# Moving the sample's feed-forward of a hybrid encoder layer into the first tile's, with slabs cast on load there

**Profile.** One profiled execution on the slowest core, in us unless ns is written; L12 is line 12 of the kernel. 1 busy time (PEld: TensorE's weight loads), 2 busy tenths in 40 slices (PEclk: granted clock), 3 DMA queues, 4 the chain that ended last, 5 costly groups with the idle time before them and its releaser, 6 DMA issues.

```text
span 1847.6 us, 38417 instructions; the slowest of 8 cores (1839.0 to 1847.6 us)
## 1 busy us (share of the span) xinstructions
PE 1692.1 (92%) x13446; PEld 981.6 (53%) x13649; DVE 971.5 (53%) x2637; ACT 817.6 (44%) x1532; POOL 96.5 (5%) x180
## 2 busy tenths in 40 slices
PE   1689968787999999999999999999999999999997
PEld 0345535665555555555555555555555555555443
DVE  4267565765555565555555555555555555543210
ACT  4568534544543354345434543454345433442210
POOL 2110011100000000000000000000000000000000
PEclk9999987788999999999999999999999999999998
DMA  9899685896223422342234223422342234224543
GB/s 193 187 204 219 152 140 178 156 223 194 104 107 128 169 103 103 127 165 103 102 128 164 101 106 127 165 103 103 127 170 104 104 126 160 92 92 143 183 154 122
DMA packets 49545, 260.09 MB, mean 141 GB/s; under 512 B 5712, under 2 KB 9712, under 8 KB 25680
## 3 DMA queue, kind: packets, MB, share of 16 engines
q1 hardware_dynamic: 25872, 172.79, 26.9%
q0 software_dynamic: 23488, 84.84, 20.4%
HBM read 260.99 MB, written 34.48 MB: 160 GB/s over the span
## 4 chain that ended last, share of the span: by engine, by line
PE 78%; DMA 7%; DVE 5%; issue 4%; ACT 4%; POOL 1%; DVEq 0%; ACTq 0%; POOLq 0%; SPq 0%
PE psp L461 22%; PE psp L483 22%; PE psp L235 13%; PE psp L317 6%; PE psp L445 6%; DMA sb_h2T<-w_ada 2%; DMA wdn_s<-sb_fs 2%; DMA wdn_s<-sb_uT 2%; ACT sb_uT L615 1%; PE psp L413 1%; PE psp L435 1%; PE psp L425 1%; DVE sb_hT L948 1%; ACT sb_PmA L615 1%; ACT sb_Eo L615 1%
## 5 line engine op out<-in xcount | busy, mean ns | idle before, releaser
L461 PE MATMUL psp<-sb_h2T,sb_fs 128*128 128x512 bf16 x1972 | 463.7, 380 | 7.3 <-DMA sb_fs<-wup_s 3.0
L483 PE MATMUL psp<-sb_uT,sb_fs 128*128 128x512 bf16 x1975 | 461.0, 379 | 4.0 <-issue 0.2
L461 PEld LDWEIGHTS psp<-sb_h2T,sb_fs 128*128 128x128 bf16 x2048 | 193.2, 98 | 204.0 <-issue 5.4
L483 PEld LDWEIGHTS psp<-sb_uT,sb_fs 128*128 128x128 bf16 x2048 | 193.4, 98 | 201.2
L615 ACT ACTIVATE sb_uT<-psp 128x512 bf16<-128x512 f32 x288 | 172.1, 597 | 248.8 <-PE psp L461 235.6
L953 DVE SCALAR_TENSOR_TENSOR sb_xr<-psp,sb_modT,sb_xr 128x128 f32<-128x128 f32 (+1 forms) x320 | 119.9, 425 | 276.5 <-PE psp L445 148.7
L235 PE MATMUL psp<-sb_win,sb_hT 128*128 128x512 bf16 (+3 forms) x1018 | 230.6, 367 | 3.7 <-issue 1.4
L943 DVE TENSOR_TENSOR sb_uT<-sb_uT 128x512 bf16<-128x512 bf16 x256 | 108.2, 423 | 212.8 <-ACT sb_uT L615 212.5
L235 PEld LDWEIGHTS psp<-sb_win,sb_hT 128*128 128x128 bf16 (+1 forms) x1056 | 105.3, 101 | 107.3 <-issue 11.3
L615 ACT ACTIVATE sb_sq<-sb_xr 128x1024 f32<-128x1024 f32 x48 | 99.0, 2062 | 117.1 <-DVE sb_rs L963 90.1
L317 PE MATMUL psp<-sb_hT,sb_win 128*128 128x128 bf16 (+1 forms) x2112 | 128.1, 219 | 0.7 <-DVE sb_G L943 0.5
(11 more groups left out here) (214 smaller groups left out, 1765.3 us busy)
## 6 DMA issues: line engine op xcount, KB each, us to landing
sb_fs<-wup_s SPq DMA_DIRECT2D x64, 1024.0 KB, 4.8
sb_fs<-wdn_s SPq DMA_DIRECT2D x64, 1024.0 KB, 5.1
sb_xr<-xp SPq DMA_DIRECT2D x8, 2048.0 KB, 13.9
sb_xb<-xmb SPq DMA_DIRECT2D x32, 512.0 KB, 6.5
ym<-sb_xr POOLq DMA_DIRECT2D x64, 256.0 KB, 4.4
sb_xr<-xm POOLq DMA_DIRECT2D x12, 1024.0 KB, 7.4
sb_fs<-w_ada POOLq DMA_DIRECT2D x24, 256.0 KB, 21.6
sb_h2T<-w_ada POOLq DMA_DIRECT2D x24, 256.0 KB, 27.1
```

The lines of the kernel that those rows point to most:

```text
L461: i = e.matmul(pb, lhsT=fs[q % 2][:, kc, (s % 4) * 128:(s % 4 + 1) * 128], rhs=h2T[u % 2][:, kc, :], start=(kc == 0), stop=(kc == KC - 1))
L483: i = e.matmul(pb, lhsT=w[:, j, :], rhs=uT[:, j, :], start=(j == 0), stop=(j == 31))
```

**Starting point.**

- time, three runs (us): 1851.38 median, 1847.43 to 2135.89
- span of the profiled execution, slowest core: 1847.6 us (cores 1839.0 to 1847.6)
- TensorE busy: 1692.1 us (92%)
- VectorE, ScalarE busy: 971.5, 817.6 us
- granted TensorE clock, mean: 0.968
- up and down projections of the tiles, busy: 463.7 and 461.0 us
- 60 to 273 us (prompt part and block 0): TensorE busy 180.33 us, clock 0.93, DMA share 0.86
- 100 to 120, 120 to 140, 140 to 160, 160 to 180 us: DMA share 1.07, 1.04, 1.04, 1.06
- 273 to 320 us (block 1 and part of 2): TensorE busy 38.35 us, clock 0.74, DMA share 0.68
- 669 to 855 us (a whole tile): TensorE busy 183.15 us, clock 1.00, DMA share 0.35

**Reference program.**

```python
def trunk_layer(x, c, mixers, w_ada, ...):
    sh1, sc1, ga1, sh2, sc2, ga2 = ada_modulation(c, w_ada, b_ada, x.dtype)   # SiLU(c) @ w_ada (1024 x 6144) + b
    h = rmsnorm(x, g_norm1) * (1 + sc1) + sh1
    z = h @ w_in                                   # q, k, v, gates of mLSTM; q, k, v of windowed attention
    ...
    x = x + ga1 * (concat(mlstm_out, attn_out) @ w_out)
    h2 = rmsnorm(x, g_norm2) * (1 + sc2) + sh2
    u = jnp.square(jax.nn.relu(h2 @ w_up))         # 1024 x 4096
    x = x + ga2 * (u @ w_down)                     # 4096 x 1024
    return x, state

xp, st_p = trunk_layer(xp, c_prompt, prompt_mixers, *weights)   # 4 sequences of 8192 tokens
xs, st_s = trunk_layer(xs, c_sample, smix, *weights)            # 8 sequences of 32 tokens, same weights
```

**Change tried.** The sample's groups move into the first tile's list: after every fourth up (down) slab group of tile 0 there is one sample group on the same slab. Tile 0's slabs are cast on load by the GpSimd queue into `fs[0]` and `fs[1]` and stored to scratch from there; the SyncE queue reads scratch only from tile 1 on. Modulation slabs 4 to 11 get other buffers and later places: 4 to 7 in prompt tiles 3, 4, 6 and 7, 8 to 11 in blocks 0 and 1.

```diff
-        wa = [fs[0], fs[1], h2T[0], h2T[1]]
+        wa = [fs[0], fs[1], h2T[0], h2T[1]] * 2 + [fs[0], fs[1], uT[:, 0:8, :], uT[:, 8:16, :]]
...
-        if NPT >= 8:
-            MODS = {1: [4], 2: [5], 3: [6], 4: [7], 5: [8], 6: [9, 10], 7: [11]}
...
+        MODS = {NPT - 5: [4], NPT - 4: [5], NPT - 2: [6], NPT - 1: [7]}
+        MODK = {0: [8, 9], 1: [10, 11]}
...
-        FL = [ffn_list() for u in range(NMT)]
-
-        FS = [("ups", s) for s in range(8)] + [("dns", s) for s in range(8)]
-        slot_s = [fs[0][:, :, :], fs[1][:, :, :], h2T[1][:, :, :]] + [uT[:, 8 * i:8 * i + 8, :] for i in range(3)]
...
+        def first_list():
+            out = []
+            for kind, s in ffn_list():
+                out.append((kind, s))
+                if s % 4 == 3:
+                    out.append(("ups" if kind == "up" else "dns", s // 4))
+            return out
+
+        FL = [first_list() if u == 0 else ffn_list() for u in range(NMT)]
 
         def ffn_upto(k, x, pos):
-            if 2 <= k <= 5:
-                n = 4 * (k - 2) + (x >= 9) + (x >= 11) + (x >= 12) + (x >= 14)
-                a = pos.get("s", 0)
-                pos["s"] = max(a, n)
-                return 0, FS[a:n]
...
         def slab_free(q):
             u, i = divmod(q, 16)
+            if u == 0:
+                return ("p_us", i + 1) if i < 8 else ("p_ds", i - 7)
...
+            def slab_in(q):
+                if q < 16:
+                    e.wait_ge(S("ld_ff%d" % (q % 2)), 16 * (q // 2 + 1))
+                else:
+                    e.wait_ge(S("ld_fs%d" % (q % 2)), 16 * (q // 2 - 7))
...
                 ffn(k, 11)
+                for j in MODK.get(k, []):
+                    mod(j)
...
-            for j in range(4, 8):
-                load_wa(j)
+            load_wa(4)
+            load_wa(5)
...
-            for j in range(8, 12):
+            for j in range(6, 10):
                 load_wa(j)
...
-            e.wait_ge(S("p_mod"), 12)
-            for q in range(3):
-                load_sl(q)
             e.wait_ge(S("p_pkv"), 1)
-            e.wait_ge(S("p_stp"), NPT)
-            for q in range(3, 6):
-                load_sl(q)
-            for q in range(6):
-                store_sl(q)
+            load_wa(10)
+            load_wa(11)
...
-            for q in range(6, 16):
-                nm, v = used_s(q - 6)
-                e.wait_ge(S(nm), v)
-                e.wait_ge(S("st_sl%d" % (q % 6)), 16 * (q // 6))
-                load_sl(q)
-                if q >= 9:
-                    store_sl(q - 3)
-            for q in range(13, 16):
-                store_sl(q)
+
+            def load_ff(q):
+                if q < 2:
+                    e.wait_ge(S("p_mod"), 9 + q)
+                else:
+                    nm, v = slab_free(q - 2)
+                    e.wait_ge(S(nm), v)
+                    e.wait_ge(S("st_ff%d" % (q % 2)), 16 * (q // 2))
+                src = wup_d[q] if q < 8 else wdn_d[q - 8].rearrange("p j n -> p (j n)").rearrange("p (a b) -> p a b", b=512)
+                e.dma_start(out=fs[q % 2][:], in_=src).then_inc(S("ld_ff%d" % (q % 2)), 16)
+
+            def store_ff(q):
+                dst = wup_s[q] if q < 8 else wdn_s[q - 8].rearrange("p j n -> p (j n)").rearrange("p (a b) -> p a b", b=512)
+                e.wait_ge(S("ld_ff%d" % (q % 2)), 16 * (q // 2 + 1))
+                e.dma_start(out=dst, in_=fs[q % 2][:]).then_inc(S("st_ff%d" % (q % 2)), 16)
+
+            load_ff(0)
+            load_ff(1)
+            store_ff(0)
+            store_ff(1)
+            for q in range(2, 16):
+                load_ff(q)
+                store_ff(q)
+                if q >= 10:
+                    store_y(0, q - 10)
```

More of the change, by code:

```diff
@@ L143, in build_program @@
         place = {}
-        if NPT >= 8:
-            MODS = {1: [4], 2: [5], 3: [6], 4: [7], 5: [8], 6: [9, 10], 7: [11]}
-        else:
-            MODS = {0: [4, 5, 6, 7], NPT - 1: [8, 9, 10, 11]}
+        MODS = {NPT - 5: [4], NPT - 4: [5], NPT - 2: [6], NPT - 1: [7]}
+        MODK = {0: [8, 9], 1: [10, 11]}
         def x2v(k):
@@ L165, in ffn_list @@
             return [("up", s) for s in range(32)] + [("dn", s) for s in range(32)]
-        FL = [ffn_list() for u in range(NMT)]
-        FS = [("ups", s) for s in range(8)] + [("dns", s) for s in range(8)]
-        slot_s = [fs[0][:, :, :], fs[1][:, :, :], h2T[1][:, :, :]] + [uT[:, 8 * i:8 * i + 8, :] for i in range(3)]
[L172 to L176, removed]
-        def ffn_upto(k, x, pos):
-            if 2 <= k <= 5:
-                n = 4 * (k - 2) + (x >= 9) + (x >= 11) + (x >= 12) + (x >= 14)
-                a = pos.get("s", 0)
-                pos["s"] = max(a, n)
-                return 0, FS[a:n]
+        def first_list():
[6 more added lines that the diff above has]
+        FL = [first_list() if u == 0 else ffn_list() for u in range(NMT)]
+        def ffn_upto(k, x, pos):
             u, q = divmod(k - 6, 4)
@@ L242, in mod @@
                     for kc in range(KC):
-                        i = e.matmul(pb[:, q * 2:q * 2 + 2], lhsT=wa[j % 4][:, kc, q * 128:(q + 1) * 128], rhs=siluT[:, kc, :], start=(kc == 0), stop=(kc == KC - 1))
+                        i = e.matmul(pb[:, q * 2:q * 2 + 2], lhsT=wa[j][:, kc, q * 128:(q + 1) * 128], rhs=siluT[:, kc, :], start=(kc == 0), stop=(kc == KC - 1))
                 i.then_inc(S("p_mod"), 1)
@@ L457, in ffn @@
                         if s % 4 == 0:
-                            e.wait_ge(S("ld_fs%d" % (q % 2)), 16 * (q // 2 + 1))
+                            slab_in(q)
                         pb = fring(("up", u, s), "a_re", 32 * u + s + 1)
@@ L465, in ffn @@
                             e.wait_ge(S("d_h2s"), 1)
-                        e.wait_ge(S("ld_sl%d" % (s % 6)), 16 * (s // 6 + 1))
                         pb = fring(("ups", s), "a_us", s + 1)
@@ L469, in ffn @@
                             for kc in range(KC):
-                                i = e.matmul(pb[:, m * TS:(m + 1) * TS], lhsT=slab_s(s)[:, kc, m * 128:(m + 1) * 128], rhs=h2s[:, kc, :], start=(kc == 0), stop=(kc == KC - 1))
+                                i = e.matmul(pb[:, m * TS:(m + 1) * TS], lhsT=fs[s % 2][:, kc, m * 128:(m + 1) * 128], rhs=h2s[:, kc, :], start=(kc == 0), stop=(kc == KC - 1))
                         i.then_inc(S("p_us"), 1)
@@ L488, in ffn @@
                             e.wait_ge(S("d_us"), 8)
-                        q = 8 + s
-                        e.wait_ge(S("ld_sl%d" % (q % 6)), 16 * (q // 6 + 1))
                         pb = fring(("dns", s), "d_ys", s + 1)
-                        w = slab_s(q).rearrange("p a b -> p (a b)").rearrange("p (j n) -> p j n", n=128)
+                        w = fs[s % 2].rearrange("p a b -> p (a b)").rearrange("p (j n) -> p j n", n=128)
                         for j in range(32):
@@ L810, in ffn @@
                             e.wait_ge(S("kv_outs"), 32)
[L811 to L814, removed]
+                            e.wait_ge(S("p_mod"), 12)
                         act(uT[:, s, :], bank(place[("up", u, s)]), AF.Relu, "a_re")
@@ L1228, in h2 @@
                 tl, b = divmod(k - 1, 4)
-                if b == 0 and tl == 1:
-                    e.wait_ge(S("p_ds"), 7)
-                    e.wait_ge(S("st_sl2"), 48)
+                if b == 0 and tl < 2:
+                    e.wait_ge(S("p_mod"), 8)
                 if b == 0 and tl >= 2:
@@ L1423, in vector_program @@
                 ffn(k, 11)
+                for j in MODK.get(k, []):
+                    mod_add(j)
                 if k == 0:
@@ L1465, in load_wa @@
                 for h in range(4):
-                    e.dma_start(out=wa[j % 4][:, 2 * h:2 * h + 2, :], in_=wada_d[j, :, 2 * h:2 * h + 2, :]).then_inc(S("ld_wa%d" % (j % 4)), 16)
+                    e.dma_start(out=wa[j][:, 2 * h:2 * h + 2, :], in_=wada_d[j, :, 2 * h:2 * h + 2, :]).then_inc(S("ld_wa%d" % (j % 4)), 16)
             e.wait_ge(S("ld_c"), 16 * NCONST)
@@ L1483, in gpsimd_program @@
             e.dma_start(out=wout[:], in_=wout_d).then_inc(S("ld_wout"), 16)
[L1485 to L1492, removed]
-            e.wait_ge(S("p_mod"), 12)
-            for q in range(3):
-                load_sl(q)
-            e.wait_ge(S("p_pkv"), 1)
-            e.wait_ge(S("p_stp"), NPT)
-            for q in range(3, 6):
-                load_sl(q)
-            for q in range(6):
-                store_sl(q)
+            e.wait_ge(S("p_pkv"), 1)
+            load_wa(10)
+            load_wa(11)
             e.dma_start(out=oks_d[0:128 - TS, :], in_=ck_d[TS:128, :]).then_inc(S("cc_out"), 16)
@@ L1513, in gpsimd_program, with store_y @@
             e.dma_start(out=ons_d, in_=nvec[:]).then_inc(S("st_outs"), 16)
-            for q in range(6, 16):
-                nm, v = used_s(q - 6)
-                e.wait_ge(S(nm), v)
-                e.wait_ge(S("st_sl%d" % (q % 6)), 16 * (q // 6))
-                load_sl(q)
-                if q >= 9:
-                    store_sl(q - 3)
```

(20 more changed lines are left out.)

**Estimate beforehand.** It took a chain through TensorE, ScalarE and VectorE to bound blocks 1 to 5, and TensorE from block 6. Sum: 1851 - 8 - 3 + 15 + 3 + 14 = 1872 us; likeliest 1868, range 1847 to 1895.

**After the run.** Slower: a run takes 1.4% more time than it did.

The changed kernel takes 1875.8 us (median of 4 runs, 1867.5 to 1879.8) against 1851.1 us: ratio 1.0137, 95% interval 1.0108 to 1.0167, some 25 us slower. Executions in which half of the chip ran at a clearly lower granted clock, as one of the kernel before did (2135.9 us), are left out of the ratios and ranges. The profiled execution spans 1873.0 us on its slowest core, core 0 (cores 1859.6 to 1873.0). Core 0 of the kernel before spans 1845.5 us, so the two traces of core 0 are set against one another, one execution of each.

What follows compares the result with a forecast made beforehand.

Steps and rivals of the forecast that it cites:

- The sample's groups: From block 6 on, where TensorE is full: 16 sample groups of 0.95 us are paid in full, 15 us.
- The shared PSUM banks: First tile's feed-forward: the group behind each sample group finds its bank's eviction only a microsecond old, 3 us in all.
- The slabs: First tile's cast loads: 13.5 us a slab against 12.6 us of use, about 1 us stall for each of 14, 14 us.
- Blocks 1 to 5: Slab traffic there delays block 6's first up projection from 433.0 to 441.09; all 8 us should go.
- The wait for a scratch slab: Before block 6's first up projection: 3.01 us, counted within the 8 us expected to go.
- The prompt part: DMA full between 100 and 180 us; two modulation slabs leave, two come later: an estimated 3 us gained.
- The gains of 11 us: Ahead of block 6: 8 us from blocks 1 to 5 and 3 us from the prompt part.
- the strongest way to the other side: Casts hide wholly, prompt part and blocks 1 to 5 give back 8 and 14 us: 1847 us; no own chance given.

**Why the prediction's total held and where its steps missed.**

**The main cause.** The change took the sample's feed-forward out of blocks where TensorE had idle time, and put it into blocks where it had none. Where they stood before, the sample's matmuls were free: with them cut to a few in the kernel before, the time stayed the same (ratio 1.0001, 0.9990 to 1.0012). Where they stand now they are paid. Call the time from block 6's q projection to block 10's, the four blocks that carry the first tile's feed-forward, tile 0: it took 185.6 us before on every core, and 205.2 to 215.4 us after. With 14 of its 16 cast loads taken out and the sample's groups on the six PSUM banks of the mixing, no longer on the two of the feed-forward, so that little but their matmuls is left of the change in tile 0, it took 200.7 us on every core, and the kernel was 0.74% slower (0.49 to 0.98%), near 14 of the 25 us. What stands on top of that is waits, for slabs and for PSUM banks, and matmuls at a lower clock behind them.

**The sample's groups, predicted 15 us as 16 groups of 0.95 us.** The mechanism was right: work put into full blocks is paid. That the size fits too is in part luck. The 0.95 us that the profile gives one group overlaps what follows by 0.15 us, so the groups alone cost 16 times 0.8 us, 12.8 us. The rest of the 15.1 us is mostly short waits (3.3 us in that tile against 1.5 before the change), which the prediction did not have.

**The shared PSUM banks, predicted 3 us in all, a little behind each group.** The total was near, the spread was not: with the cast loads out and the banks as in the change, tile 0 took 203.0 us, 2.3 us more than with the other banks, and TensorE of core 0 waited 4.5 us for VectorE, in two waits. Most of that is one wait in block 9. The feed-forward has two banks. A sample group between two groups of the tile takes the one, so the next group needs the bank just filled, and VectorE empties it only after its work on the next tile's normalised input. In the changed kernel, core 0, the last sample group before it and then the wait:

```profile
636.67 0.95 PE L491 MATMUL psp<-sb_uTs,sb_fs 128*128 128x32 bf16 x32
637.47 0.36 PE L339 MATMUL psp<-sb_lf,sb_cst 128*128 128x4 f32 x2
637.77 0.19 PE L340 MATMUL psp<-sb_ones_f,sb_lf 128*4 128x1 f32 x2
637.89 0.67 PE L419 MATMUL psp<-sb_vsw,sb_PmA 128*128 128x65 bf16 x16
641.89 3.57 PE L482 MATMUL psp<-sb_uT,sb_fs 128*128 128x512 bf16 x8 [3.34 <-DVE sb_xr L949]
```

and VectorE's timeline in that time, where the emptying of the bank (`sb_xr<-psp`) stands behind nine operations on `sb_h2T`:

```profile
637.09 1.22 DVE L939 TENSOR_TENSOR sb_h2T<-sb_xr,sb_rs 128x1024 bf16<-128x1024 f32 x1
638.42 2.67 DVE L944 TENSOR_SCALAR sb_h2T<-sb_h2T,sb_gam,sb_modT 128x512 bf16<-128x512 bf16 x8
641.01 0.74 DVE L949 SCALAR_TENSOR_TENSOR sb_xr<-psp,sb_modT,sb_xr 128x512 f32<-128x512 f32 x1
```

**The slabs, predicted 14 us as 1 us on each of 14.** The prediction had every load at 13.5 us, one behind the other, and so 1 us late for a slab that lasts 12.6 us. With 14 cast loads out tile 0 took 203.0 us on each core, with them 205.2 to 215.4: the slabs cost 2 us on the luckiest core, 6 us in the median and 12 us on the slowest, which sets the time. (In the whole time this hardly shows: with the cast loads out the kernel was 1.16% slower than before, with them 1.37%, and the intervals overlap.) So the total is near for the slowest core, but the way to it was not: the 14 loads of core 0 took 11.0 us on average, and only two more than 12.6 us. The predicted length came from a load of the kernel before that was called issued to an idle queue, at 328.09, landed at 340.05. Three more loads were issued before it landed:

```profile
331.53 0.54 POOL L1487 DMA_DIRECT2D sb_fs<-w_up  x1 [2.90 <-PE psp L470]
333.87 0.53 POOL L1487 DMA_DIRECT2D sb_h2T<-w_down  x1 [1.80 <-PE psp L470]
337.77 0.53 POOL L1487 DMA_DIRECT2D sb_uT<-w_down  x1 [3.37 <-PE psp L470]
```

The first load of tile 0, issued to an idle queue with no store beside it, took 9.4 us on core 0. What the slowest core paid is 7.4 us in four waits (5.7 us in three for up slabs, 1.7 us in one for a down slab), and 5 us of a cost that the prediction had no term for: TensorE was busy 204.0 us in tile 0 against 199.0 with the cast loads out, with the same number of matmuls, which ran at a lower clock behind the waits. Core 0's loads took 12.1, 14.2 and 13.6 us around its longest wait. The waits fall unevenly over the slabs. The sample groups of core 0 that end slabs 0 and 1 start 12.5 us apart (453.8 and 466.3), those of slabs 2 and 3 only 10.0 us (476.8 and 486.8), since the places of the feed-forward in a block are not evenly spaced in time; the load that met the short one made a wait of 4.06 us, and the eight matmuls behind it took 3.29 us instead of 1.89.

**Matmuls and slabs hide one another.** The sum of the prediction took them as separate. Each figure here is of one execution. With the cast loads out, cutting the sample's matmuls shortened tile 0 by 7.6 us; with them in, by 3.9 us in the median of the cores and by 0.6 us on core 0, where three loads came back to back at 12.4 to 13.2 us. So a change that only spared TensorE here would be given back in part as waits for slabs.

**Blocks 1 to 5, predicted 8 us gained.** This step failed. In the median of the cores they took 158.8 us before and 158.5 after (core 0: 158.8 and 158.5), though the DMA share from 345 to 436 us (core 1) fell from between 0.93 and 1.02 to 0.07 or less. The prediction took a period of 30.45 us for all blocks, and charged what was over it to the slab traffic. But the step from block 5 to block 6 is 35.7 us before and 35.2 us after on core 0: it holds the first up group, and TensorE waits 3.5 or 3.6 us in it for the gates on VectorE, which prepares the first tile's input there. The longest of these waits, core 0, before and after:

```profile
PE psp L351 <- DVE sb_A L943: 3.5, 1, 3.5
PE psp L345 <- DVE sb_A L939: 3.6, 1, 3.6
```

The wait for a scratch slab, 3.01 us, was one core's, core 2, which was the slowest of that trace; core 7 had 1.8 us and the other six none. On core 2 blocks 1 to 5 did go from 163.6 to 158.4 us. But a gain on one core is worth no more to the kernel than what this core is behind the next: core 2 spanned 1847.6 us, core 0 1845.5, so at most 2.1 us.

**The prompt part, predicted 3 us gained.** This failed too: block 1's q projection starts at 281.2 us before and 280.5 after, in the median of the cores. From 60 to 273 us the DMA share of core 0 fell from 0.85 to 0.71, and what ScalarE waited there for the tiles' input fell from 6.0 to 3.0 us, but TensorE was as busy as before (180.9 and 181.0 us) and block 1 began no earlier (282.9 and 283.0). That was read from the two traces, and no run isolated it.

**Why the total held.** The sum gave 1872 us, and 1868 was called likeliest, 8 us below the measured 1875.8. Tile 0 was sized well in sum: 15 and 3 and 14 us predicted, 15.1 and 2.3 and 12.4 us measured on core 0, with a groups' price that was too high and had no waits in it, and a slab term that reached its size another way. The gains of 11 us did not come. That the sum is off by 4 us and not by 11 is luck: the smaller costs in tile 0 give back 2 us, the last part of the kernel was 2.1 us shorter, and the slowest core before was 2.1 us behind core 0. Even the strongest way to the other side, loads hidden wholly and 22 us given back ahead of block 6, needed the gains that no trace shows.

What stays open: the last part, from block 10 to the end, is about 2 us shorter on core 0 after the change (1216.1 against 1218.2), and nothing here was run on it. The new places of the modulation slabs were not run alone either; that block 1 begins no later and blocks 1 to 5 take no longer is all that the traces say of them. Why the cast loads of two neighbouring cores can be slow together is not known.

**What to carry to other kernels.**

Before small work is moved to save traffic, ask of both places how busy the engine is: here the matmuls of the same 16 groups were free in blocks with TensorE busy 25 of 31 us and cost their full 12.8 us, and more, where it was busy 184.1 of 185.6. Set a double-buffered load against the shortest interval between two buffers coming free, not the mean, and on the slowest core: here loads of 11.0 us on average, for slabs that last 12.6 us and more, still made four waits, the longest where the interval was 10.0 us. A group put in between others on a ring of two banks makes the next one need the bank just filled; here one such wait was 3.3 us.

**What the runs showed of the hardware.**

A matmul of 32 columns with its own 128 x 128 weight load was issued every 25 ns at full clock: 32 of them in 0.80 us (453.81 to 454.62 us), where the ones of 128 columns took 56 ns (32 from 441.49 to 443.27). The profile gives one weight load 98 ns (mean of the feed-forward's in the kernel before), so the loads must overlap: their length is not what each matmul costs. The Trainium skill, page TensorE: Matmul & The Clock Gate, section Back-to-back issue gap, gives about 60 cycles, or 25 ns, for 1 to 64 columns at the full clock, as the gap of matmuls without their weight loads. The trace agrees, and shows the same 25 ns with a weight load for each.

Taking matmuls away lowered the clock. In the kernel before, core 1, from 345 to 375 us, the granted clock was 0.83, and 0.77 with the sample's matmuls cut; three blocks there (2 to 4) took 94.4 us instead of 92.9 with fewer matmuls to do, blocks 1 to 5 together 158.4 instead of 158.9, and the time of the whole stayed the same. TensorE's clock has two levels, 1.2 and 2.4 GHz, and a mean between them is a mix. In the changed kernel eight matmuls took 3.29 us directly after 4.06 us of waiting, and 1.89 us at full clock.

Cast loads of one slab (2 MB of float32 to 1 MB of bf16) took 8.2 to 14.2 us from issue to landing in tile 0 of the changed kernel, and differed between cores that do the same. With the sample's groups on the mixing's PSUM banks and the cast loads in, two neighbouring cores, 6 and 7, were slow together, by some 20 us in tile 0, and not so with the cast loads out. A bf16 slab read back from scratch on the SyncE queue took 4.8 us (up) or 5.1 us (down) in the kernel before, in the median. The Trainium skill, page DMA: Bandwidth & Descriptors, section SWDGE vs HWDGE vs iDMA, says that a cast during the DMA can be issued from GpSimd only. No run here shows that restriction itself. The Trainium skill, page DMA: Bandwidth & Descriptors, section Bandwidth, says that two cores of one memory domain each get about half of its bandwidth, some 358 GB/s, when both stream. The trace does not show this to be why a pair was slow: from 540 to 590 us slow core 6 moved 149 GB/s and core 2 moved 186 GB/s, with its neighbour core 3 at 189, all far below that figure.
